# Latent attention with five packed units a head, three-bank minima and exponentials, and 256-column value products

## The edit

The six steps become five units a head. A0, A1 and A2 are the late tile's first three key blocks, B is the early tile's first. X is packed: its rows 64 to 127 hold the early tile's queries against key block 1, and a second product puts the first 64 of the late tile's queries against block 3 into its rows 0 to 63; the other queries of the two tiles see no key of those blocks. The three banks of A get one reduction and one exponential. The queries are scaled by the negative softmax scale beforehand, so the bias is a plain minimum. High and low parts of a block of turned weights lie side by side, and one value product takes both, 256 columns wide. Score tiles no longer rotate: each unit has its bank, and the pipeline runs over three heads (scores of head k, turns and most values of k-1, the rest of k-2; `made(h)`, left out below, skips heads that don't exist). The normalizing and the diagonal move from VectorE to GpSimd.

```diff
 # phase_keys
+                scale = 1.0 if j < OLAT else -MLA_SCALE
-                    out = nc.scalar.activation(to[rows, half, 0:OWN], ps[rows, j % BANKS, 0:OWN], ACT.Copy)
+                    out = nc.scalar.activation(to[rows, half, 0:OWN], ps[rows, j % BANKS, 0:OWN], ACT.Copy, scale=scale)
...
-                    out = nc.vector.tensor_tensor(to[rows, half, OWN:2 * OWN], ps[rows, j % BANKS, 0:OWN], high, ALU.subtract)
+                    out = nc.vector.scalar_tensor_tensor(out=to[rows, half, OWN:2 * OWN], in0=ps[rows, j % BANKS, 0:OWN], scalar=scale, in1=high, op0=ALU.mult, op1=ALU.subtract)
...
 # phase_latent_attention
-    S_BANKS = 5
-    RING = 4
...
+    A0, A1, A2, X, B, INV = range(6)
+    UNITS = 5
+    TURNS = 6
+    SPLIT_RING = 4
...
 # ScalarE
+            def high(h, u):
+                n = h * UNITS + u
+                act.wait_ge(turned, h * TURNS + u + 1)
+                at_least(act, pv_done, n - SPLIT_RING + 1)
+                nc.scalar.activation(split[:, n % SPLIT_RING, :, 0, :], ps_t[:, u % 2, :, :], ACT.Copy).then_inc(high_made, 1)
+            def exponential(h, to, scores, column, bias_made, done):
+                act.wait_ge(bias_made, h + 1)
...
+                nc.scalar.activation(to, scores, ACT.Exp, bias=least[:, h % 2, column:column + 1], scale=-1.0, accum_out=sums[:, h % 2, column:column + 1]).then_inc(done, 1)
+            for k in range(HEADS + 2):
+                    high(k - 1, A0)
+                    high(k - 1, A1)
+                    nc.scalar.activation(y_low[:, :, :, :], ps_y[HD:P, :, :, :], ACT.Copy).then_inc(y_low_made, 1)
+                    high(k - 1, A2)
+                    exponential(k, w_a[:, k % 2, :], ps_s[:, 0:3, :].rearrange("p a b -> p (a b)"), 0, a_bias, a_exp)
+                    high(k - 1, X)
+                    exponential(k, w_x[:, k % 2, :], ps_s[:, X, :], 1, x_bias, x_exp)
+                    high(k - 1, B)
+                    exponential(k, w_b[:, k % 2, :], ps_s[:, B, :], 2, b_bias, b_exp)
+                    nc.scalar.activation(shares[rows_of(k - 1), :, :], ps_t[0:HD, INV % 2, 0:2, :], ACT.Copy).then_inc(shares_made, 1)
 # GpSimd
+            for k in range(1, HEADS + 2):
...
+                    nc.gpsimd.tensor_scalar(total[:, 0:1], sums[:, h % 2, 1:2], half[:, 0:1], sums[:, h % 2, 0:1], ALU.mult, ALU.add)
+                    nc.gpsimd.tensor_scalar(total[:, 1:2], sums[:, h % 2, 1:2], half[:, 1:2], sums[:, h % 2, 2:3], ALU.mult, ALU.add).then_inc(total_made, 1)
...
+                    nc.gpsimd.tensor_tensor(y_all[rows, :, :], y_sum[rows, :, 0, :], y_sum[rows, :, 1, :], ALU.add).then_inc(y_all_made, 1)
...
+                    nc.gpsimd.tensor_tensor(to, y_all[rows, :, :], shares[rows, :, :], ALU.mult).then_inc(y_made, 1)
...
+                        out = nc.gpsimd.tensor_scalar(diagonal[:, tile, :], R["ident"][:, :], inverse[:, 1 - tile:2 - tile], None, ALU.mult)
...
 # VectorE
+            def low(h, u):
+                n = h * UNITS + u
+                dve.wait_ge(high_made, n + 1)
+                nc.vector.tensor_tensor(split[:, n % SPLIT_RING, :, 1, :], ps_t[:, u % 2, :, :], split[:, n % SPLIT_RING, :, 0, :].bitcast(F32), ALU.subtract).then_inc(low_made, 1)
+            for k in range(HEADS + 2):
+                    low(k - 2, B)
+                    minimum(k, 0, ps_s[:, 0:3, :].rearrange("p a b -> p (a b)"), a_done, a_least)
+                    low(k - 1, A0)
+                    minimum(k, 1, ps_s[:, X, :], x_done, x_least)
+                    nc.vector.tensor_tensor(mine[0:HALF, 0:1], mine[0:HALF, 0:1], mine[0:HALF, 1:2], ALU.min).then_inc(a_bias, 1)
+                    nc.vector.tensor_tensor(y_sum[rows_of(k - 2), :, :, :], ps_y[0:HD, :, :, :], y_low[:, :, :, :], ALU.add).then_inc(y_sum_made, 1)
+                    low(k - 1, A1)
+                    minimum(k, 2, ps_s[:, B, :], b_done, b_least)
+                    nc.vector.tensor_tensor(mine[HALF:P, 2:3], mine[HALF:P, 2:3], mine[HALF:P, 1:2], ALU.min).then_inc(b_bias, 1)
+                    nc.vector.tensor_copy(mine[0:HALF, 1:2], mine[0:HALF, 0:1])
+                    nc.vector.tensor_copy(mine[HALF:P, 1:2], mine[HALF:P, 2:3]).then_inc(x_bias, 1)
+                    nc.vector.reciprocal(inverse[:, :], total[:, :]).then_inc(inverse_made, 1)
+                    low(k - 1, A2)
+                    low(k - 1, X)
 # TensorE
+            def slot_free(h, u):
+                if u >= 2:
+                    pe.wait_ge(low_made, h * UNITS + u - 1)
+                elif u == A0:
+                    at_least(pe, low_made, h * UNITS)
+                else:
+                    at_least(pe, shares_made, h)
+            def values(h, u):
+                n = h * UNITS + u
+                pe.wait_ge(low_made, n + 1)
...
+                for b in range(4):
+                    turned_weights = split[:, n % SPLIT_RING, b, :, :]
+                    if u == X:
+                        pe.matmul(ps_y[:, 1, :, 0:HALF], value(12 + b), turned_weights[:, :, 0:HALF], start=False, stop=False, skip_group_check=True)
+                        mm = pe.matmul(ps_y[:, 0, :, HALF:P], value(4 + b), turned_weights[:, :, HALF:P], start=False, stop=False, skip_group_check=True)
+                    else:
+                        tile, j = (0, 0) if u == B else (1, u)
+                        mm = pe.matmul(ps_y[:, tile, :, :], value(4 * j + b), turned_weights, start=False, stop=u == B and b == 3, skip_group_check=True)
+            for k in range(HEADS + 2):
+                    at_least(pe, a_exp, k)
+                    for j in range(3):
+                        mm = product(ps_s[:, j, :], k, P, P, j, True)
+                    values(k - 2, X)
+                    values(k - 2, B)
+                    turn(k - 1, A0)
+                    turn(k - 1, A1)
+                    at_least(pe, x_exp, k)
+                    product(ps_s[:, X, :], k, 0, P, 1, False)
+                    product(ps_s[0:HALF, X, :], k, P, HALF, 3, True).then_inc(x_done, 1)
+                    turn(k - 1, A2)
+                    values(k - 1, A0)
+                    at_least(pe, b_exp, k)
+                    product(ps_s[:, B, :], k, 0, P, 0, True).then_inc(b_done, 1)
+                    turn(k - 1, X)
+                    values(k - 1, A1)
+                    turn(k - 1, B)
+                    values(k - 1, A2)
+                    pe.wait_ge(diagonal_made, k)
+                    slot_free(k - 1, INV)
+                    for tile in range(2):
+                        mm = pe.matmul(ps_t[0:HD, INV % 2, tile, :], R["ones"][:, 0:HD], diagonal[:, tile, :], start=True, stop=True)
```

More of the change, by code:

```diff
@@ L597, in query_high @@
                     other = slice((1 - half) * HD, (2 - half) * HD)
-                    nc.scalar.activation(to[other, half, 0:OWN], ps[rows, j % BANKS, 0:OWN], ACT.Copy)
-                    out = nc.scalar.activation(to[rows, half, 0:OWN], ps[rows, j % BANKS, 0:OWN], ACT.Copy)
+                    nc.scalar.activation(to[other, half, 0:OWN], ps[rows, j % BANKS, 0:OWN], ACT.Copy, scale=scale)
+                    out = nc.scalar.activation(to[rows, half, 0:OWN], ps[rows, j % BANKS, 0:OWN], ACT.Copy, scale=scale)
                 out.then_inc(job_high, 1)
@@ L754, in query_low @@
                     high = to[rows, half, 0:OWN].bitcast(F32)
-                    nc.vector.tensor_tensor(to[other, half, OWN:2 * OWN], ps[rows, j % BANKS, 0:OWN], high, ALU.subtract)
-                    out = nc.vector.tensor_tensor(to[rows, half, OWN:2 * OWN], ps[rows, j % BANKS, 0:OWN], high, ALU.subtract)
+                    scale = 1.0 if j < OLAT else -MLA_SCALE
+                    nc.vector.scalar_tensor_tensor(out=to[other, half, OWN:2 * OWN], in0=ps[rows, j % BANKS, 0:OWN], scalar=scale, in1=high, op0=ALU.mult, op1=ALU.subtract)
+                    out = nc.vector.scalar_tensor_tensor(out=to[rows, half, OWN:2 * OWN], in0=ps[rows, j % BANKS, 0:OWN], scalar=scale, in1=high, op0=ALU.mult, op1=ALU.subtract)
                 out.then_inc(job_low, 1)
@@ L1260, in phase_latent_attention @@
 def phase_latent_attention(nc, W, R, L):
-    S_BANKS = 5
-    RING = 4
[L1264 to L1275, removed]
+    A0, A1, A2, X, B, INV = range(6)
+    UNITS = 5
+    TURNS = 6
+    SPLIT_RING = 4
+    HALF = P // 2
     with Scope(nc, "m") as s:
@@ L1278, in phase_latent_attention @@
         mq, mq_r, krot = L["mq"], L["mq_r"], L["krot"]
[L1279 to L1287, removed]
+        w_a = s.sb("w_a", [P, 2, 3 * TG])
+        w_x, w_b = s.sb("w_x", [P, 2, TG]), s.sb("w_b", [P, 2, TG])
+        split = s.sb("split", [P, SPLIT_RING, 4, 2, P], F32R)
+        zeros = s.sb("zeros", [P, TG], F32R)
+        half = s.sb("half", [P, 2])
+        least = s.sb("least", [P, 2, 3])
+        sums = s.sb("sums", [P, 2, 3])
         total = s.sb("total", [P, 2])
@@ L1290, in phase_latent_attention @@
         diagonal = s.sb("diagonal", [P, 2, P])
-        y_low = s.sb("y_low", [HD, OWN])
-        y_sum = s.sb("y_sum", [HD, OWN])
```

(238 more changed lines are left out.)

## The computation

```python
scores = (einsum('bqhd,bkhd->bhqk', qn, kn) + einsum('bqhr,bkr->bhqk', qr, kr)) * (MLA_QK_DIM ** -0.5)
allowed = k_chunk[None, :] <= q_chunk[:, None]           # chunk of 64 tokens
scores = where(allowed, scores, finfo(float32).min)
p = softmax(scores, axis=-1)
mla_out = einsum('bhqk,bkhd->bqhd', p, v)
...
mix = concatenate([sb_out, mla_out]) @ w_o               # then LayerNorm, MLP, LayerNorm
```

## Where the time went without the edit

| | before |
|---|---|
| profiled execution, its own time | 927.11 us |
| span of its slowest core | 925.6 us (cores 913.8 to 925.6) |
| TensorE busy | 770.2 us (83%) |
| VectorE busy | 545.6 us (59%) |
| ScalarE busy | 392.0 us (42%) |
| GpSimd busy | 283.6 us (31%) |
| latent stage, first to last score product | 555.2 to 649.5 us |

### One profiled run, no edit

The page is one execution under the profiler, slowest core; times in us unless marked ns, Lnnn a source line. Parts: engine busy times, 40 slices in busy tenths (PEclk is TensorE's granted clock), DMA queues, the critical chain, the costliest instruction groups (busy, mean ns, idle before and its releaser), DMA issues. The chain is left out here.

```text
span 925.6 us, 14062 instructions; the slowest of 8 cores (913.8 to 925.6 us)
## 1 busy us (share of the span) xinstructions
PE 770.2 (83%) x4348; PEld 663.3 (72%) x4348; DVE 545.6 (59%) x809; ACT 392.0 (42%) x695; POOL 283.6 (31%) x166
## 2 busy tenths in 40 slices
PE   2569989999999999575687768999774998999993
PEld 2559768887987887474576556778763897999992
DVE  4652785676378365444499986777457245333336
ACT  1043234125124224543576644666543454555540
POOL 0064214014012105521396640000046684444310
PEclk9989989999999999997699998999787899999997
DMA  8926678368458467776898527241097355555501
GB/s 239 307 70 196 195 244 280 97 208 249 144 178 244 152 205 229 234 243 257 258 298 274 182 92 252 76 170 50 2 270 268 117 162 182 182 183 183 182 1 45
DMA packets 90248, 171.25 MB, mean 185 GB/s; under 512 B 4096, under 2 KB 55200, under 8 KB 88032
## 3 DMA queue, kind: packets, MB, share of 16 engines
q1 hardware_dynamic: 90176, 170.36, 57.9%
HBM read 129.19 MB, written 41.16 MB: 184 GB/s over the span
## 5 line engine op out<-in xcount | busy, mean ns | idle before, releaser
L1601 POOL TENSOR_TENSOR f_up_l<-f_up_raw,f_up_h 128x2048 fp32r<-128x2048 f32 x16 | 74.8, 4678 | 88.7 <-ACT f_up_h L1555 88.7
L1677 DVE TENSOR_TENSOR f_a_l<-f_act,f_a_h 128x256 fp32r<-128x256 f32 x32 | 29.2, 914 | 84.5 <-ACT f_a_h L1589 84.3
L670 POOL TENSOR_TENSOR r_hq<-k_h_f,k_h_h 128x512 fp32r<-128x512 f32 (+1 forms) x40 | 49.0, 1240 | 91.8 <-ACT k_h_h L564 91.7
L105 PE MATMUL f_ps_u<-r_wk,f_up_h 128*128 128x256 f32 x256 | 73.2, 286 | 0.1
L106 PE MATMUL f_ps_u<-r_wk,f_up_l 128*128 128x256 f32 x256 | 73.0, 285 | 0.0
L107 PE MATMUL f_ps_u<-r_wk,f_up_h 128*128 128x256 f32 x256 | 73.0, 285 | 0.0
L1640 DVE TENSOR_TENSOR f_down_l<-r_down_raw,f_down_h 128x2048 fp32r<-128x2048 f32 x18 | 48.3, 2687 | 40.3 <-ACT f_down_h L1560 40.3
L105 PE MATMUL k_ps<-k_h_h,k_wk_h 128*128 128x512 f32 (+1 forms) x160 | 59.1, 369 | 1.8 <-POOL r_hq L670 1.7
L106 PE MATMUL k_ps<-k_h_h,k_wk_l 128*128 128x512 f32 (+1 forms) x160 | 58.9, 368 | 0.0
L107 PE MATMUL k_ps<-r_hq,k_wk_h 128*128 128x512 f32 (+1 forms) x160 | 58.9, 368 | 0.0
L105 PE MATMUL k_ps<-k_wv_h,k_h_h 128*128 128x512 f32 (+1 forms) x144 | 56.9, 395 | 0.0
(11 more groups left out here) (278 smaller groups left out, 2258.9 us busy)
## 6 DMA issues: line engine op xcount, KB each, us to landing
a_raw<-w_ada SPq DMA_DIRECT2D x32, 512.0 KB, 5.2
k_scratch<-k_keys SPq DMA_DIRECT2D x32, 512.0 KB, 4.9
v_scratch<-k_vals SPq DMA_DIRECT2D x32, 512.0 KB, 4.8
l_vpair<-v_scratch SPq DMA_DIRECT2D x8, 2048.0 KB, 10.1
f_up_raw<-w_up SPq DMA_DIRECT2D x16, 1024.0 KB, 6.5
r_down_raw<-w_down SPq DMA_DIRECT2D x16, 1024.0 KB, 5.0
a_x<-x SPq DMA_DIRECT2D x16, 512.0 KB, 7.2
b_raw<-w_ada SPq DMA_DIRECT2D x8, 1024.0 KB, 22.8
```

Of the source, the lines that this page charges most:

```text
L105: pe.matmul(out, wh, xh, start=first, stop=False)
L670: nc.gpsimd.tensor_tensor(low_of(g, k), h_f[:, read(g, k) % F_RING, 0:columns_of(g)], high_of(g, k).bitcast(F32), ALU.subtract).then_inc(t ...
L1601: nc.gpsimd.tensor_tensor(up_l[:, i % SLOTS, :, :], up_raw[:, i % SLOTS, :, :], up_h[:, i % SLOTS, :, :].bitcast(F32), ALU.subtract).then_ ...
L1677: nc.vector.tensor_tensor(a_l[:, f % 3, :], act2[:, f % 2, :], a_h[:, f % 3, :].bitcast(F32), ALU.subtract).then_inc(al_made, 1)
```

## Timing with the edit

Slower: a run takes 1.2% more time than it did.

| | before | after |
|---|---|---|
| median, lowest to highest | 924.16 us, 920.83 to 953.61 (5 runs) | 952.79 us, 932.19 to 984.65 (5 runs) |
| ratio to before, 95% interval | | 1.0122, 1.0081 to 1.0163 |
| profiled execution, its own time | 927.11 us | 936.55 us |
| span of its slowest core | 925.6 us | 935.0 us |
| TensorE / VectorE / ScalarE / GpSimd busy | 770.2 / 545.6 / 392.0 / 283.6 us | 760.1 / 532.2 / 382.6 / 310.2 us |

The change made the kernel 1.2% slower; the ratio leaves out runs in which a die ran at a lower clock, as it did in three of the five after (the other two took 932.19 and 936.55 us), and so it is smaller than the ratio of the medians. The last line counts, on each core, from the start of the first rotary score product of the stage (line 1416 before, 1463 after) to the first product of the next stage.

The account below looks back on a forecast made before the run. TensorE was taken to set the latent stage's pace. With added waits, eight heads save 4 us and the shorter drain 2 to 3, taking the profiled 927 us to 920 us, range 906 to 948.

Parts of the forecast that it names:

- TensorE sets the pace, and the change takes work off it: Latent stage: TensorE sets the pace, and its score products, turns and value products lose 1.35 us a head.
- A head took 12.1 us, with TensorE busy for 11.18: Latent stage before the change: one head takes 12.1 us, TensorE busy 11.18, VectorE 9.50, ScalarE 7.98.
- 1.35 us of TensorE's work saved in a head: TensorE, per head: turns 0.55 us less, value products about 0.9 less, clearing product about 0.1 more.
- About 1 us of waiting before the turn of X and 1 us before that of B: TensorE waits for VectorE's in-order queue; a head takes 10.5 to 12.4 us, likely 11.6, 4 us less over eight heads.
- A drain shorter by 2 to 3 us: End of the latent stage: a shorter drain gives 2 to 3 us beyond the 4 us from eight heads.
- The way to the other side: Latent stage: idling lowers TensorE's granted clock, a head takes 14.5 us, ending near 945 us; slower by over 2%: chance 0.06.
- VectorE saves at most about 0.7 us on the minima: VectorE, per head: minima save at most about 0.7 us if a reduction grows with its columns.

## Looking back

### Why the prediction was wrong

The forecast was 920 us, a small gain, with a range from 906 to 948 us; the kernel became 1.2% slower. **The main cause** is that TensorE stands idle 2.9 us in each head of latent attention (0.9 us before the change), in two waits for VectorE operations that were queued behind minima of scores not yet computed: 1.5 us for the addition of an earlier head's output, which must free the output bank, and 1.4 us for the low part of unit A2 (the remainder that VectorE subtracts out of a bank of turned weights), which must free that bank for the turn (the transposing on TensorE) of unit B. With both operations merely moved forward in VectorE's queue, and with them the reciprocal and, in ScalarE's queue, the copy that the addition reads, the kernel took 915.61 us, 0.9896 of the time before (0.9873 to 0.9918). Moving the addition and its copy alone gave 0.9999, moving the low part and the reciprocal alone 1.0017.

- *TensorE sets the pace, and the change takes work off it.* Right once the waits are gone: it was then busy for 10.5 of 11.1 us a head, and when the wide value products were taken apart again the head grew to 12.0 us. In the changed kernel itself the two waits set the pace together with its work.
- *A head took 12.1 us, with TensorE busy for 11.18.* Too short: that stretch of the trace ended 0.3 us before the next head's same product. From head to head it is 12.42 us, with 11.5 busy.
- *1.35 us of TensorE's work saved in a head.* Too much: its busy time fell from 11.5 to 10.6 us, by 0.87. A set of four turns had been priced at 0.55 us from one weight load's start to the next. From product to product it is 0.36 us; the rest was loading that overlaps the product before. And a value product of 256 columns costs 0.13 us where 0.11 was assumed. Both stand in the timeline of TensorE in the changed kernel: four value products from 608.59 to 609.11 us, four turns from 615.02 to 615.38 (start and duration in us):

```profile
608.59 0.69 PE L1499 MATMUL m_ps_y<-m_split,l_vpair 128*128 128x256 f32 x4
609.11 1.04 PE L1469 MATMUL m_ps_t<-r_ident,m_w_a 128*128 128x128 f32 x8
...
615.02 0.60 PE L1469 MATMUL m_ps_t<-r_ident,m_w_x 128*128 128x128 f32 x4
615.38 0.72 PE L1499 MATMUL m_ps_y<-m_split,l_vpair 128*128 128x256 f32 x4
```

  By these prices the saving is about 0.8 us (0.36 for the turns, 32 x 0.11 less 16 x 0.13 less 8 x 0.11 = 0.56 for the values, 0.12 back for the wider clearing product), near the 0.87 measured.
- *About 1 us of waiting before the turn of X and 1 us before that of B, so that a head takes 10.5 to 12.4 us, likely 11.6, 0.5 less than it was thought to take.* This is the step that failed. The kind of wait was seen, and the one before B was nearly right (1.4 us). What the sum left out is the clearing of the output bank, which waits for the addition of an earlier head's output: 1.5 us. The wait before X did not come: the low part it needs was done at 613.90 us, and TensorE, held up by the first wait, came to the turn at 615.02; with the addition moved forward none came either. 10.6 us of work and 2.9 us of waits make the 13.6 us measured, 1.1 us more than before. The forecast missed a head's change by 1.65 us (0.5 less expected, 1.15 more measured): 1.17 of it are idle time (1.77 in the sum, which is 11.6 less the 9.83 of work it left; 2.94 measured), and 0.48 the work that was not saved.
- *A drain shorter by 2 to 3 us.* Wrong, and no row stood behind the term. From the last rotary score product to the next stage's first product six cores took 16.5 us before and 19.1 to 19.2 after; cores 6 and 7 took 19.2 to 19.5 and 20.1 to 20.2. There the last head's turns, high parts, low parts and value products wait for one another with no other head's scores between, and at the end its output goes through four operations on three engines one after the other, from 671.57 to 674.81 us on the core of the profile. With both operations moved forward the drain took 17.2 to 17.3 us.
- *The way to the other side: the clock falls because TensorE idles.* It did not in the heads: the granted clock stayed at 1.00, its upper level, with 2.9 us idle in 13.56. It did fall toward the lower level in the drain of core 6, but in both kernels (0.51 from 660 to 666 us before, after 4.6 us in which TensorE was busy for 3.2; 0.58 from 664.9 to 669 us after, after 3.5 us in which it was busy for 1.7). On core 2, with like waits, it stayed at 1.00 through the drain's products; what made the difference is not shown. The slower outcome came from the waits themselves.
- *VectorE saves at most about 0.7 us on the minima.* It saved less, and it did not matter: one reduction of 1536 columns took 1.76 us, three of 512 take 2.05 (3 x 0.684), so 0.3 us. VectorE's busy time in a head fell from 9.7 to 7.8 us, and TensorE waited for it more than before. What counted was the place of an operation in the queue, not the load of the queue.

The Trainium skill, page "PSUM — Partial Sum Buffer", section "Engine vs sequencer instructions", says that the queues of ScalarE, VectorE and GpSimd are strictly first in, first out. The trace agrees: the addition's input was complete at 611.57 us and the addition began at 612.62, behind a minimum that was itself waiting until 611.65.

### What to carry to other kernels

When a pipeline is rebuilt over several heads, write down for each wait of the pacing engine which queue serves it and what stands ahead of it there, and take the bank releases (the reader that must finish before a bank is cleared or refilled) along with the data. In an in-order queue, put an operation that frees a bank ahead of one that waits for the pacing engine's next result; here such moves of two operations, with the copy and the reciprocal that go with them and without any change to the work, turned a loss of 1.2% into a gain of 1.0%. Price a product from product start to product start, not from one weight load to the next, and a head from one point of it to the same point of the next head: the stretch that served as a head here was 0.3 us short.

### What the runs showed of the hardware

A reduction on VectorE out of the score banks took 0.684 us for 512 columns (before) and 1.758 us for 1536 (after), which by these two points is an estimated 0.15 us fixed and 1.05 ns a column; the three-bank exponential on ScalarE took 1.54 us plus 0.19 us for reading its sum, where three single ones took 3 x (0.68 + 0.20) = 2.6 us. The groups by line and form, after, 580 to 650 us:

```profile
L1420 DVE TENSOR_REDUCE m_least<-m_ps_s 128x1 f32<-128x1536 f32 x6 | 10.5, 1758 | 11.4 <-PE m_ps_s L1463 11.4
...
L1347 ACT ACTIVATE m_w_a<-m_ps_s,m_least 128x1536 f32<-128x1536 f32 x5 | 7.7, 1542 | 0.1
...
L1403 POOL TENSOR_SCALAR m_diagonal<-r_ident,m_inverse 128x128 f32<-128x128 f32 x10 | 5.9, 598 | 9.2 <-DVE m_inverse L1452 9.2
```

The Trainium skill, page "VectorE: DVE Perf Modes", section "The TRN2 errata", gives (N + 151) / 0.96 ns for a float32 addition of two tensors with N columns, measured at 512 and 2048; by that an estimate for 1536 columns is 1757 ns, and this reduction, another operation and out of the score banks, took 1758. The diagonal cost 598 ns a tile on GpSimd against 284 ns on VectorE before. No wait of TensorE for it is among the waits of the heads above; its move was not tried by itself.
